# Modulation vectors as columns from one ring of sums, in a two-block transformer kernel

### What is the reference?

```python
def mod_vectors(cvec, w_mod, b_mod):
    m = jax.nn.silu(cvec) @ w_mod + b_mod
    return jnp.split(m, N_MOD, axis=-1)            # 9 vectors of 1024

def sandwich_ffn(x, w_gate_up, w_down, g_pre, g_post, shift, scale, gate):
    h = modulate(rms_norm(x, g_pre), shift, scale)  # h * (1 + scale) + shift
    return x + 0.5 * gate * rms_norm(swiglu(h, w_gate_up, w_down), g_post)

for l in range(2):      # vectors 0, 1, 2: first feed-forward; 3, 4, 5: mixer; 6, 7, 8: second feed-forward
    x, ctx = sandwich_ffn(x, ..., mx[0], mx[1], mx[2]), sandwich_ffn(ctx, ..., mc[0], mc[1], mc[2])
    out_x, out_c = token_mix(modulate(...mx[3], mx[4]), modulate(...mc[3], mc[4]), ...)
    x = x + mx[5] * rms_norm(out_x, g[3])
    x = sandwich_ffn(x, ..., mx[6], mx[7], mx[8])
    # the context likewise with mc[5] to mc[8], in layer 0 only
```

### What was edited?

All vectors but vector 1 of layer 0 are summed on VectorE. Their units ride in both products of the feed-forwards (`SIDE` for gate-up from the second pair of units on, `SIDE_DOWN` for down), 34 halves where there were 26; `pre` has no plain units any more. The sums go into a ring of seven tiles with one more for the context's; of the two streams each is added to itself across the partitions' halves, so that one tile holds both, and the pick gives columns directly: four matmuls with the sum as weights and two columns of ones. For vectors 5 to 8 of layer 1 only x's stream is summed. Gates get bias and gain as columns and are written to DRAM column by column, one element at a time, with a buffer for each gate, and spread from there as before. Picks come three ticks after the sum, and the mixers' projections tick after each tile.

```diff
+RING = 7
-SIDE = {(0, 0): [(0, 2), (0, 3), (0, 4), (0, 6)], (0, 1): [(1, 0), (1, 1), (1, 2, 1)],
-        (1, 0): [(1, 3), (1, 4), (1, 6), (1, 5, 1)]}
+SIDE = {(0, 0): [(0, 2), (0, 3), (0, 4), (0, 5)], (0, 1): [(0, 8), (1, 0), (1, 1), (1, 2)], (1, 0): [(1, 5), (1, 6)]}
+SIDE_DOWN = {(0, 0): [(0, 6), (0, 7)], (0, 1): [(1, 3), (1, 4)], (1, 0): [(1, 7), (1, 8)]}
+SIDE_AT, SIDE_DOWN_AT = range(1, NF // 2 - 2), range(2, NF // 2 - 1)
+def streams(l, v):
+    return 1 if l and v >= 5 else 2
...
# weight_stream: no plain units in pre, side units in both products
-        push(("mod", l, 5), "plain", 2 if l else None)
-        push(("mod", l, 8), "plain")
-            push(("mod", 1, 2), "plain", 2)
+        push_down(dn1[l, 0], (l, 0))
...
# Feed.tick
+        self.ticks += 1
+        if self.taken:
+            yield ("take", *self.taken.pop(0))
+        if self.summed and self.ticks - self.summed[0][1] >= 3:
+            what = self.summed.pop(0)[0]
+            self.picked += 1
+            self.taken.append(what)
+            yield ("pick", *what)
...
# TensorE, pick
-                        for s in range(2):
-                            i = e.matmul(b[0:2, :], cs("pick")[:, 2 * s:2 * s + 2], acc[acc_of[l, v, h] % 2][s],
-                                         start=s == 0, stop=s == 1)
+                        for k in range(4):
+                            i = e.matmul(b[:, 2 * k:2 * k + 2], a_[:, 128 * k:128 * k + 128], cs("pick")[:, o:o + 2],
+                                         start=True, stop=True)
...
# TensorE, pre
-                    for _ in range(fill[i]):
-                        next(filled)
-                for _ in filled:
-                    pass
...
# VectorE, side_sum, after the sums
+                if u and ns == 2:
+                    w.wait_ge(*V.at(("sum", l, v, h, 7, 1)))
+                    e.tensor_tensor(a_[0:64, :], a_[0:64, :], a_[64:128, :], ALU.add).then_inc(
+                        *V.up(("half", l, v, h)))
+                    w.wait_ge(*V.at(("half", l, v, h)))
+                    e.tensor_tensor(a_[64:128, :], SUM2[0:64, :], SUM2[64:128, :], ALU.add).then_inc(
+                        *V.up(("side", l, v, h)))
...
# the projections of the mixers, after each tile
+                        mod_steps(feed.tick())
...
# GpSimd's queue
-                e.dma_start(grow, mrow[0:2, :]).then_inc(*LD["grow"].up((l, v)))
+            def gate_store(l, v):
+                w.wait_ge(*V.at(("gcol", l, v, 1)))
+                for s in range(streams(l, v)):
+                    i = e.dma_start(bass.AP(grow[l, v].tensor, s * D, [[1, 128], [128, 8], [1, 1]]), gcol[:, :, s:s + 1],
+                                    allow_slow_non_contiguous=True)
...
# the mixer's bias loads
-                w.wait_ge(*V.at(("mrow", l, 7, 1)))
-                w.wait_ge(*T.at(("vt", l, 7)))
+                w.wait_ge(*T.at(("pick", l, 7 + l, 1)))
```

More of the change, by code:

```diff
@@ L113, in __init__ @@
         self.hold, self.until = False, 8
-        self.sums, self.picked, self.summed, self.rest = 0, 0, [], []
+        self.sums, self.picked, self.summed, self.taken, self.ticks = 0, 0, [], [], 0
     def unit(self):
@@ L132, in due @@
                 if what[3] == 0:
-                    if self.sums - self.picked >= 2:
+                    if self.sums - self.picked >= RING:
                         return
@@ L136, in due @@
                 else:
-                    self.summed.append((what[0:3], self.count))
+                    self.summed.append((what[0:3], self.ticks))
             if kind == "cut":
@@ L143, in due @@
             yield n
[L145 to L154, removed]
-    def tick(self):
[L157 to L160, removed]
+    def tick(self):
+        self.ticks += 1
[6 more added lines that the diff above has]
+            yield ("pick", *what)
     def every(self):
         while self.summed:
-            yield self.pick()
-        yield from self.finish()
+            what = self.summed.pop(0)[0]
+            self.picked += 1
+            yield ("pick", *what)
+            yield ("take", *what)
 GATE = {2: (1, True), 5: (3, False), 8: (5, True)}
+GATES = [(l, v) for l in range(2) for v in GATE]
 PRE_GAIN = {1: 0, 4: 2, 7: 4}
@@ L213, in units_of, with side_of @@
         raise ValueError(kind)
[L215 to L226, removed]
+    def side_of(vectors, steps):
+        q = [(*x, h, u) for x in vectors for h in range(2) for u in range(2)]
+        res = [[] for _ in range(NF // 2)]
+        for i, what in enumerate(q):
+            res[steps[i * len(steps) // len(q)]].append(what)
         return res
@@ L241, in push_gu @@
         us = units_of(("gu", w))
-        side = side_of(key)
+        side = side_of(SIDE.get(key, []), SIDE_AT)
         for j in range(NF // 2):
@@ L245, in push_gu, with push_down @@
                 stream.append(u + ("cut", None))
-                cut_at = 1 if j else 0
-                for what in side[j][cut_at:] if i else side[j][:cut_at]:
+                for what in side[j][i::2]:
                     stream.append(side_src(*what) + ("side", what))
+    def push_down(w, key=None):
+        side = side_of(SIDE_DOWN.get(key, []), SIDE_DOWN_AT)
+        for j, u in enumerate(units_of(("out", w, NF))):
+            stream.append(u + ("cut", None))
+            for what in side[j]:
+                stream.append(side_src(*what) + ("side", what))
     for h in range(2):
@@ L265, in weight_stream @@
             stream.append(u + ("cut", None))
-        push(("mod", l, 8), "plain")
         push_gu(gu1[l, 1], (l, 1))
-        push(("out", dn1[l, 1], NF), "cut")
-        if l == 0:
-            push(("mod", 1, 2), "plain", 2)
+        push_down(dn1[l, 1], (l, 1))
     at = {"att": len(stream)}
@@ L290, in weight_stream @@
     order = [n for n in range(len(stream)) if stream[n][3] != "side"]
[L291 to L298, removed]
+    return stream, order, at
 def build(nc, a, out):
@@ L323, in build @@
         mtmp = sb("mtmp", [128, 8, 2])
+        gcol = sb("gcol", [128, 8, 2])
         posi = sb("posi", [128, 2], I32)
@@ L369, in build @@
         MROW = U0 + 11264
-        mrow = at(MROW, D)
-        bg = at(MROW + 1024, 2, 512)
-        acc = [[at(MROW + 2048 + 512 * i, 512) for i in range(2)], [at(MROW + 3584 + 512 * i, 512) for i in range(2)]]
+        SUMS = [at(MROW + 512 * i, 512) for i in range(RING)]
+        SUM2 = at(MROW + 512 * RING, 512)
+        mrow = at(MROW + 2048, D)
         ACT_AT = U0
@@ L416, in build @@
         rpbs = nc.dram_tensor("rpbs", (64, 7440), F32).ap()
-        grow = nc.dram_tensor("grow", (2, D), F32).ap()
+        grow = {x: nc.dram_tensor(f"grow{x[0]}{x[1]}", (2, D), F32).ap() for x in GATES}
         PS = ["first", "F00", "M0", "F01", "F10", "M1", "F11", "AT", "G0", "ML", "G1"]
@@ L548, in mod_steps @@
                     if what == "pick":
-                        fill = ("pick", l, v, h)
-                        b = bank(fill)
+                        fill, o = ("pick", l, v, h), 2 * (2 - streams(l, v))
+                        b, a_ = bank(fill), SUMS[acc_of[l, v, h] % RING]
                         w.wait_ge(*LD["cst"].at("cst"))
                         w.wait_ge(*V.at(("side", l, v, h)))
-                        for s in range(2):
-                            i = e.matmul(b[0:2, :], cs("pick")[:, 2 * s:2 * s + 2], acc[acc_of[l, v, h] % 2][s],
-                                         start=s == 0, stop=s == 1)
+                        for k in range(4):
+                            i = e.matmul(b[:, 2 * k:2 * k + 2], a_[:, 128 * k:128 * k + 128], cs("pick")[:, o:o + 2],
+                                         start=True, stop=True)
                         i.then_inc(*T.up(fill))
                         ring.full(fill)
-                        feed.picked += 1
                         for _ in feed.due():
                             pass
-                    elif v not in GATE:
-                        vector_turn(l, v)
             def pre(P):
[L565 to L569, removed]
                 for i in range(PRE_TILES[P]):
-                    for _ in range(fill[i]):
-                        next(filled)
                     w.wait_ge(*V.at(("dg", P, i)))
@@ L607, in gate_up @@
                         mod_steps(feed.tick())
-                assert not feed.summed and not feed.rest
+                assert len(feed.summed) < 2 and not feed.taken
             def out_product(P, nk, left):
@@ L683, in mixer @@
                     project(("pj", l, g), tts[g], flush)
-                    if g == MIX_ORDER[0]:
-                        mod_steps(feed.every())
+                    assert len(feed.summed) < 2 and not feed.taken
                     if g < 2:
@@ L1055, in tensor_program @@
                     pass
-                mod_steps([("pick", 0, 0, h)])
-                feed.summed.clear()
-            vector_turn(0, 0)
+                mod_steps(feed.every())
             vector_turn(0, 1)
@@ L1178, in pre @@
```

(120 more changed lines are left out.)

70 lines of the change are left out of this document (20 added, 50 removed).

### What did one profiled run look like?

One profiled execution on the slowest core, in us unless ns is written; L12 is line 12 of the kernel. 1 busy time (PEld: TensorE's weight loads), 2 busy tenths in 40 slices (PEclk: granted clock), 3 DMA queues, 4 the chain that ended last, 5 costly groups with the idle time before them and its releaser, 6 DMA issues.

```text
span 2804.2 us, 31212 instructions
## 1 busy us (share of the span) xinstructions
PE 2627.1 (94%) x13088; PEld 2115.7 (75%) x13088; DVE 1451.4 (52%) x2189; ACT 994.9 (35%) x1455; POOL 82.6 (3%) x102
## 2 busy tenths in 40 slices
PE   5999998999699999899999898998999999988898
PEld 2777885756477888677887655996888799776897
DVE  6764444353654332775354455445465545565444
ACT  3221224243322222422223334344454444455433
POOL 0000001200100000100000110000000000000000
PEclk8999999999899999999999989998999999999999
DMA  7654343410444322454343423554544355433454
GB/s 252 210 181 135 120 134 114 119 44 31 136 144 142 105 98 98 143 175 148 108 148 105 114 86 108 171 183 148 184 154 150 120 165 181 151 121 105 151 181 143
DMA packets 240316, 385.93 MB, mean 138 GB/s; under 512 B 8628, under 2 KB 148020, under 8 KB 240112
## 3 DMA queue, kind: packets, MB, share of 16 engines
q1 hardware_dynamic: 236176, 372.43, 40.3%
q0 software_dynamic: 4000, 11.51, 1.6%
HBM read 382.81 MB, written 3.00 MB: 138 GB/s over the span
## 4 chain that ended last, share of the span: by engine, by line
PE 81%; DVE 8%; ACT 5%; issue 3%; DMA 1%; SPq 1%; POOL 0%; DVEq 0%; ACTq 0%; POOLq 0%
PE ps L503 25%; PE ps L505 24%; PE ps L504 24%; ACT hs L1109 2%; DVE wlo L1657 2%; ACT whi L1096 2%; PE ps L554 1%; PE ps L697 1%; PE ps L721 1%; DVE arena L1788 1%; DVE arena L1820 1%; PE ps L578 1%; PE ps L706 1%; DMA raw<-in_w_mod 1%; ACT Hhi L1150 1%
## 5 line engine op out<-in xcount | busy, mean ns | idle before, releaser
L1657 DVE TENSOR_TENSOR wlo<-raw,whi 128x2048 fp32r<-128x2048 f32 x279 | 637.3, 2285 | 953.6 <-ACT whi L1096 953.5
L1096 ACT ACTIVATE whi<-raw 128x2048 fp32r<-128x2048 f32 x279 | 532.4, 1909 | 1444.8 <-PE ps L505 1382.0
L503 PE MATMUL ps<-Hlo,whi 128*128 128x256 f32 (+1 forms) x2184 | 739.0, 338 | 47.4 <-DVE Hlo L1809 24.8
L504 PE MATMUL ps<-Hhi,wlo 128*128 128x256 f32 (+1 forms) x2184 | 734.8, 336 | 0.0
L505 PE MATMUL ps<-Hhi,whi 128*128 128x256 f32 (+1 forms) x2184 | 734.7, 336 | 0.0
L503 PE MATMUL ps<-wlo,Hhi 128*128 128x512 f32 x1504 | 599.7, 399 | 23.9 <-DVE Hlo L1809 12.1
L504 PE MATMUL ps<-whi,Hlo 128*128 128x512 f32 x1504 | 590.2, 392 | 0.0
L505 PE MATMUL ps<-whi,Hhi 128*128 128x512 f32 x1504 | 590.2, 392 | 0.0
L503 PEld LDWEIGHTS ps<-Hlo,whi 128*128 128x128 f32 x2184 | 418.5, 192 | 109.2 <-DVE Hlo L1809 26.3
L505 PEld LDWEIGHTS ps<-Hhi,whi 128*128 128x128 f32 x2184 | 418.0, 191 | 42.0
L504 PEld LDWEIGHTS ps<-Hhi,wlo 128*128 128x128 f32 x2184 | 418.7, 192 | 41.0
(11 more groups left out here) (250 smaller groups left out, 1636.5 us busy)
## 6 DMA issues: line engine op xcount, KB each, us to landing
raw<-in_w_ffn_gate_up SPq DMA_DIRECT2D x88, 1024.0 KB, 5.1
raw<-in_w_mod SPq DMA_DIRECT2D x65, 1024.0 KB, 5.1
raw<-in_w_ffn_down SPq DMA_DIRECT2D x44, 1024.0 KB, 4.9
raw<-in_ffn_w_in SPq DMA_DIRECT2D x44, 1024.0 KB, 5.1
raw<-in_attn_w_in SPq DMA_DIRECT2D x36, 1024.0 KB, 5.1
raw<-in_ffn_w_out SPq DMA_DIRECT2D x22, 1024.0 KB, 4.9
raw<-in_w_in SPq DMA_DIRECT2D x16, 1024.0 KB, 5.0
raw<-in_mlstm_w_in SPq DMA_DIRECT2D x12, 1024.0 KB, 5.2
```

The lines of the kernel that those rows point to most:

```text
L503: e.matmul(o, L[0], R[1], start=start, stop=False)
L504: e.matmul(o, L[1], R[0], start=False, stop=False)
L1096: e.activation(hi_of(n), slot(n), ACT.Copy).then_inc(*A.up(("hi", n)))
L1657: e.tensor_tensor(lo_of(n), slot(n), hi_of(n).bitcast(F32), ALU.subtract).then_inc(*V.up(("lo", n)))
```

### What were the times without the change?

| what | before |
|---|---|
| time, median of 3 | 2804.95 us |
| profiled execution | 2806.0 us, span 2804.2 us |
| PE, PEld busy | 2627.1 us (94%), 2115.7 us |
| DVE, ACT busy | 1451.4 us (52%), 994.9 us (35%) |
| mean granted TensorE clock | 0.969 |
| DMA | 385.93 MB, mean 138 GB/s |
| chain that ended last | PE 81%, DVE 8%, ACT 5%, issue 3% |

### What did the forecast say?

The prediction took the kernel as bound by TensorE wherever weights stream. Gains of 22, 18, 7 and some 6 us summed to 53 us; with 5 us given back it forecast 2757 us, range 2736 to 2784.

### Faster or slower?

The edit saved 1.2% of the run time.

| what | before | after |
|---|---|---|
| time, median | 2804.26 us (4 runs) | 2771.68 us (2769.33 to 2773.96, 4 runs) |
| ratio, 95% interval | 1 | 0.9882 [0.9865, 0.9899] |
| span of the profiled execution | 2804.2 us | 2769.7 us |
| PE, DVE busy | 2627.1, 1451.4 us | 2557.0, 1511.1 us |
| mean granted TensorE clock | 0.969 | 0.957 |

The kernel is 32.6 us faster; the prediction was 2757 us, with a range from 2736 to 2784. First the windows of the changed kernel: F00's products, then the five stretches between stages that answer to the earlier trace rows (us of PE, PEld, DVE, ACT, POOL busy with counts, then granted clock, DMA share, GB/s).

What follows compares the result with a forecast made beforehand.

Steps and rivals of the forecast that it cites:

- the stretches between stages fall by 22 us: Between stages, PE's waits for norms and turns: 30 us for all four four-tile stretches, 18.6 us for the two-tile one; 22 us less.
- The guess that the turns: In the four-tile stretches between stages: turns get a little slower at a granted clock of 0.70, so 30 us each.
- picks and transpositions, 25 us less: On PE: 26 picks of 47 us become 34 of 29 us, 18 us less; eleven transpositions of 0.62 us go, 7 us.
- The estimate of 0.85 us: PE's time for one new pick of eight two-column records, set above a transposition's 0.62 us for weights 128 wide.
- some 6 us less at the mixers' first projections: At each mixer's first projection the wait for the row, 2.14 us and the copy before it, goes; some 6 us together.
- case for a slower kernel: 20 further down-product side units each leave PE waiting 3 us, stores hold up the mixers: 2815 us; slower 0.04.
- 5 us given back for all that comes: 64 more sums and 52 half additions on DVE, down-product side units, single-element gate stores on GpSimd's queue: 5 us lost.

### Why the time fell by 33 us and not by 48

**The main cause.** The 32.6 us are what is left of two gains that the change made and two losses, with 5.9 us of gain in the second block whose cause is open. The larger gain, 25.3 us of the span, is in three waits between stages, and it comes from the order of work on VectorE: with plain units in `pre`, the gate's row sat in a PSUM bank that the next stage's first product needed, behind the split of a weight unit and behind sums that waited for their own units. In the kernel before, taking only that row out first, with all plain units kept, brought the three stretches from 32.7, 44.7 and 24.8 us to 29.4, 29.4 and 20.9, and the kernel to 2781.56 us, 24 us less. The change has no such row any more and reaches 29.0, 28.7 and 19.1 us. The other gain, 21.1 us over the three feed-forwards F00, F01 and F10, is the pick as columns and the transpositions that went with the rows. The forecast of 48 us was missed by the losses: 7.8 us at the start, where one pick for each half took the start from 72.2 to 62.2 us, and 9.8 us in the mixers, of which 8.0 went when the store of a gate was put behind the second mixer.

**Step: the stretches between stages fall by 22 us.** Right in size, 25.3 us, and in part by luck: it took the lengths from stretches with fewer plain units ("gate units"), without a reason why two of them cost nothing and four cost 4 or 16 us. The reason is not the 14.4 us of PE work of four units: with them kept and the row moved, PE is busy 23.54 us of the stretch ahead of F01, against 11.30 in the change, and the stretch is 29.4 us against 28.7. The guess that the turns (the transposing matmuls of the stretch) would slow down at a lower clock, 1 us in each of two stretches, did not come true: the clock in the four-tile stretches fell from 0.88 to 0.73 where two plain units left, and 28.7 us stayed 28.7: PE's waits in it end with VectorE (the scaled diagonals and the last split of the normed input), not with its own records. The lower clock was paid for behind the stretches, which the prediction did not count: in F00, F01 and F10 the 31st record of a product starts 0.5, 1.1 and 0.9 us later behind the first than before the change.

**Step: picks and transpositions, 25 us less.** Right as a mechanism. Put into a stream of products, a pick moved those behind it by 2.03 us before and by 0.93 us now, a transposition by 0.6 to 0.8 us (from the timelines: the time from the fifth record before it to the ninth behind it, less 0.227 us for each step between products); the forecast had 1.8, 0.85 and 0.62. In the three feed-forwards 20 old picks and 8 transpositions, 46.2 us, became 24 new picks, 22.4 us; less the 2.5 us of the lower clock that is 21.3 us, and 21.1 were measured. The other ten new picks lie at the start and in the mixers, where there were six. With the four matmuls of every pick done twice the kernel took 2800.25 us, 28.6 us more, and these three stages 7.1 us more for eight picks each: a pick costs its records, 0.11 us for each of eight. The Trainium skill, in TensorE: Matmul & The Clock Gate, section LDWEIGHTS, gives a weight load as columns divided by 1.2, in nanoseconds, which is 107 ns for 128 columns, whatever the number of rows. The 112 ns from one of the pick's records to the next at the full clock are near that. But the same records came every 213 ns at a granted clock of 0.50, and those of a transposition, whose weights have 128 columns too but two rows, every 62 ns, so the rows of this case do not bear the rule out, and what a record's 112 ns are made of stays open. The estimate of 0.85 us was reasoned from weights that are "128 wide", which those of the transposition are as well; its size was good, its reason was not.

**Step: some 6 us less at the mixers' first projections.** This failed. M0 took 236.4 us for 235.2. Before, its products stopped there for 6.2 us: two picks, 3.6 us, and the wait for the row with one transposition. That wait went, but the stream still stops for 2.75 us, behind ScalarE's split of a weight unit and its emptying of a bank, and the four picks left over from F00's down products now lie among the products, 3.7 us; 0.6 us more are the lower clock at its start, and the rest, some 0.5 us, is open. M1 took 168.0 us for 159.4, because the store of a gate, 1024 single elements that took 9.8 us to land, was issued just ahead of the mixer's bias loads on GpSimd's queue. In the ten microseconds from it on, the DMA engines moved 0.15 MB; with the store put behind the mixer they moved 1.51 MB, the bias loads landed in 3.9 us instead of 13.0, the next weight unit in 7.4 us instead of 17.5, and M1 took 160.0 us. The prediction listed such stores among what comes, with no price of their own in the 5 us for all of it, and had them hold up the mixers only in its case for a slower kernel. The Trainium skill, in DMA: Bandwidth & Descriptors, section Specifications, puts the smallest transfer at line rate at 512 bytes, with a read-modify-write below; the 15 GB/s of that stretch go the same way.

**Step left out: the start.** The prediction had no term for it. The start got 7.8 us longer, because the new loop there picks every half whose units have been issued, and both had been when the first was due: TensorE waited 14.5 us for VectorE's second sum, with products of vector 1 behind the wait whose units had landed. With one pick for each half the first product of F00 came at 62.2 us and not at 72.2, ahead of the 64.4 before the change, and the kernel took 2764.26 us, 7.4 us less.

**Step: 5 us given back for all that comes (VectorE's further sums, side units in the down products, the gates' stores).** Near in size, but not where it was looked for: the one store ahead of M1's bias loads cost 8.0 us by itself, the sums and the side units nothing that shows. VectorE's busy time in F00 rose from 217.8 to 250.6 us and in F01 from 151.2 to 246.7 us, and PE was still busy 369 to 370 of 370 to 371 us. So the case for a slower kernel (20 further side units there, each with 3 us of waiting) has no support in its larger half. They are 16 and not 20: the change has eight in each of three down products, and the kernel before had four in F00's and in F10's.

**The sum.** The forecast was 48 us. In the profiled executions the span fell by 34.5: 25.3 and 21.1 of gain, 7.8 lost at the start, 9.8 in the mixers, and 5.9 gained in the second block, which the change does not touch. Of these last 5.9 us the cause stays open; without them the forecast would have been further off. They lie almost wholly in the mLSTM (160.4 and 154.8 us), in four pieces of 0.4 to 2.7 us, and a weight unit there landed in 5.2 us and not in 6.4. All four profiles with the changed code show 838 to 839 us for the second block; the kernel before and its variant with the gate row first show 844 to 845. Giving the kernel before only the six DRAM buffers of the change left its time at 2805.56 us; the unit took 6.67 us and the second block 842.4 us.

### What carries over to other kernels?

Work that fills a wait is free only if its result's PSUM bank is emptied in time: look at which instruction releases the first product behind the wait, and move that one ahead on its in-order engine before moving the work away; here one moved piece of code, the gate row's exit from its bank, was worth 24 us, 22.5 of them in three stretches. A store of single elements is cheap by its bytes and dear by its place: put it where nothing urgent follows on its queue. And when a loop "take what is ready" replaces a fixed order, look at what it counts as ready: here it went by the units that had been issued, and so put a wait for a sum that was not made yet ahead of products whose data had landed.

### What did the runs show of the hardware?

A DMA of 4 KB in 1024 elements took 9.8 us to land (8.6 us when it was issued behind the mixer's loads), twice the 4.9 to 5.2 us of a unit of 1 MB; the ten of the changed kernel took 8.1 to 11.0 us, where a gate's row took 1.7 to 4.4 us before. In ten microseconds with such a store the engines moved 15 GB/s. A float32 matmul with 128x128 weights and two columns cost TensorE 0.22 us as two records at the full clock, against 0.90 us for two weight columns and 512 moving columns. With no work between the turns the granted clock of a four-tile stretch fell to 0.66 to 0.74 of 2.4 GHz, so nearer to 1.2 GHz, from 0.80 to 0.94. The stretch itself got no longer; of the stages behind, F01 and F10 took 1.1 and 0.9 us longer over their first 30 records, and M1 did not.
